# Doubling the inverse of a triangular chunk matrix: where the level mask is applied

## The chip, the cores and the metric

The program runs on one core of a Trainium2 chip. The core has five engines with a queue of their own each: TensorE (PE, matrix products, with PEld for the loading of its left operands), VectorE (DVE), ScalarE (ACT), GpSimd (POOL) and SyncE (SP, which here only issues transfers). Each queue is worked off in order; engines wait for each other through semaphores. The metric is the device time of one launch in microseconds, the median of several runs.

## The reference

A two-layer network is run for 128 context tokens and 256 latent tokens together, 384 in all, in fp32. Each layer is a SwiGLU block, a mixing block and a second SwiGLU block. The mixing block has three branches; the third is a two-directional recurrence with a matrix state per head (8 heads of width 64):

```
def step(S, inp):
    r_t, w_t, kk_t, a_t, k_t, v_t = inp
    sa = jnp.einsum('bhvk,bhk->bhv', S, -kk_t)
    S = S * w_t[:, :, None, :] + sa[..., None] * (kk_t * a_t)[:, :, None, :] + v_t[..., None] * k_t[:, :, None, :]
    return S, jnp.einsum('bhvk,bhk->bhv', S, r_t)
```

Because `sa` depends on the state, the steps inside a chunk of 64 tokens form a linear system with a unit triangular matrix I - L. The kernel builds (I - L)^-1 for each chunk and then steps only from chunk to chunk.

## The kernel before, in words

Most of the time goes into the projections: fp32 weights are split into a high and a low part by ScalarE and VectorE (lines 1620 and 2189) and TensorE makes three passes with them (lines 855 to 857). This case is about the recurrence, which stands in each layer between the attention and the output projection.

It is worked in 4 tiles, j = 0 to 3, of two heads each (one in each half of the 128 partitions). For each of the two directions d there are 6 chunks of 64 tokens (`NQ`), so a tensor of one direction is 128 x 384. Tiles are pipelined by hand: while tile j builds its inverses ("levels"), the chunk scan of tile j-1 (`old`) ends and the operands of tile j+1 (`nxt`) are prepared. The order of every queue is written out in one loop over j per engine, and what runs next to what follows from these orders alone. Tile 0 has no `old`, tile 3 no `nxt`.

The levels of one tile go as follows. `gram` makes the 64 x 64 products; ScalarE copies the part with L, unmasked, into `lt` (line 1861). The inverse of the 2 x 2 diagonal blocks is X = I + (L masked to level 0) (`first_level`, `first_level_done`, lines 2562, 2568, 2571). Then five doublings, n = 1 to 5, each turn the inverse of the diagonal blocks of size 2^n into that of size 2^(n+1): with M the part of L that couples two neighbouring blocks, X <- X + X M X. X is held twice, as it is (`xi`) and transposed (`xts`). Per level n and direction d:

- GpSimd multiplies `lt` by the mask of the level into `ltm` (`mask`, line 2121).
- TensorE multiplies `ltm` by `xi` into a bank (`lx_quads`).
- ScalarE copies the bank into `tl` (`level_lx`, line 1871).
- TensorE multiplies `tl` with `xts` twice, into another bank (`u_quads`) and into the first one (`ut_quads`).
- VectorE adds the two products to `xi` (`add_u`, line 2577) and `xts` (`add_ut`, line 2587; the last one of direction 1 is a copy, line 2585).

The two directions are staggered. On TensorE `level_lx0_u1(j, n)` interleaves the first product of direction 0 with the `u` product of direction 1 from the level before, `level_u0_lx1(j, n)` the `u` product of direction 0 with the first product of direction 1, and the `ut` products stand behind them. One such interleaved group with its `ut` group is called a half-level here. All TensorE work of this stage is recorded at line 1210, the helper `quads`.

Between the adds VectorE's queue has the work of the neighbours: `scan_solve` (line 2608) and `scan_state` (2591) of the old tile, `sum_decays` (2504), `centre_sums`, `prepare_norm` (2496), `prepare_keys` (2522), `prepare_queries` (2531, 2537, 2538) and `prepare_decayed` (2545, 2546) of the next one, and `tile_root` (2634) with what follows for the output of the old one. GpSimd's queue has `decay`, `rate` and `keys` of the next tile between the masks. ScalarE's has the exponentials of the next tile between the copies.

Of the kernel before, what the change touches and what calls it, by code (L numbers as in the profile page):

```python
# [29 lines left out]
TOK = TP + TS  # L30
# [211 lines left out]
def build(nc, I, O):  # L242
# [14 lines left out]
    with glob:  # L257
# [73 lines left out]
        with ExitStack() as mix:  # L331
# [27 lines left out]
            with ExitStack() as ph:  # L359
                sb("gate2_kept", [128, KD, TOK], ctx=ph)  # L360
                lora_w = sb("lora_w", [128, BW], ctx=ph)
                lora_a = sb("lora_a", [128, BW], ctx=ph)
                lora_g = sb("lora_g", [128, BW], ctx=ph)
                vtok = sb("vtok", [128, NB, NQ, CH], ctx=ph)
                with ExitStack() as same:
                    out_lo = sb("out_lo", [128, KD, TOK], F32R, same)
                ar = sb("ar", [128, 2, 2, NQ, 2, CH], ctx=ph)
                btok = sb("btok", [128, 2 * NQ, CH], ctx=ph)
                ktok = sb("ktok", [128, 2 * NQ, CH], ctx=ph)
                xt = sb("xt", [128, 2 * NQ, CH], ctx=ph)  # L370
                xi = sb("xi", [128, 2 * NQ, CH], ctx=ph)
                ltm = sb("ltm", [128, 2 * NQ, CH], ctx=ph)
                guc = sb("guc", [128, 2, TOK], ctx=ph)
                tl = sb("tl", [128, 2 * NQ, CH], ctx=ph)
                kk = sb("kk", [128, TOK], ctx=ph)
                osum = sb("osum", [128, TOK], ctx=ph)
                ksum = sb("ksum", [128, 2, TOK], ctx=ph)
                sg = sb("sg", [128, 2, TOK], ctx=ph)
                aa = sb("aa", [128, 2, TOK], ctx=ph)
                cs = sb("cs", [128, 2, TOK], ctx=ph)  # L380
                zi = sb("zi", [128, 2, TOK], ctx=ph)
                eh = sb("eh", [128, 2, 2, NQ], ctx=ph)
                gg = sb("gg", [128, 2, 2, NQ], ctx=ph)
                gnr = sb("gnr", [128, NCH, 2], ctx=ph)
# [51 lines left out]
        ltm_ready, xt0_ready, xt_ready, xi_t, xi_ready = (  # L436
            sem(n) for n in ("ltm_ready", "xt0_ready", "xt_ready", "xi_t", "xi_ready"))
# [250 lines left out]
        with nc.Fori(0, DEPTH, hint_back_edge=True) as l:  # L688
# [35 lines left out]
            with nc.Block() as block:  # L724
# [111 lines left out]
                def _(pe):  # L836
# [464 lines left out]
                    def lx_ready(j, n, d):  # L1301

                        pe.wait_ge(ltm_ready, 2 * NL * j + 2 * (n - 1) + d + 1)
                        pe.wait_ge(xi_ready, 2 * NL * j + 2 * (n - 1) + d + 1)
# [8 lines left out]
                    def lx_quads(n, d, q):  # L1313
                        return quads(lx_bank(n, d)[:, q * CH:(q + 1) * CH], ltm[:, NQ * d + q, :], xi[:, NQ * d + q, :],
                                     True, True, d == 1)
# [293 lines left out]
                def _(act):  # L1609
# [246 lines left out]
                    def gram(j, p):  # L1856
                        n, bank = 6 * j + p, pb[(p + 2) % 4]
                        if j >= 1 and p == 0:
                            act.wait_ge(ltm_ready, 2 * NL * j)
                        act.wait_ge(gram_done, n + 1)  # L1860
                        done(act.activation(lt[:, 2 * p:2 * p + 2, :],
                                            bank[:, :].rearrange("p (u c) -> p u c", u=2)[:, :, 0:CH], ACT.Copy), lt_ready)
# [5 lines left out]

                    def level_lx(j, n, d):
                        act.wait_ge(tl_done, 2 * NL * j + 2 * (n - 1) + d + 1)  # L1870
                        done(act.activation(tl[:, NQ * d:NQ * d + NQ, :].rearrange("p q s -> p (q s)"), lx_bank(n, d)[:, 0:TOK], ACT.Copy
                                       ), tl_ready)
# [67 lines left out]
                    for j in range(NB):  # L1940
# [25 lines left out]
                        level_lx(j, 1, 0)  # L1966
# [3 lines left out]
                        level_lx(j, 1, 1)  # L1970
# [10 lines left out]
                        level_lx(j, 2, 0)  # L1981
# [3 lines left out]
                        level_lx(j, 2, 1)  # L1985
                        if nxt:
                            key_factor(g0)
                        level_lx(j, 3, 0)
                        if nxt:
                            key_factor(g1)  # L1990
                        level_lx(j, 3, 1)
                        if old:
                            tile_square(s)
                        level_lx(j, 4, 0)
                        if nxt:
                            exp_reads(g1)
                        level_lx(j, 4, 1)
                        if nxt:
                            exp_writes(g1)
                        level_lx(j, 5, 0)  # L2000
# [5 lines left out]
                        level_lx(j, 5, 1)  # L2006
# [41 lines left out]
                def _(pool):  # L2048
# [63 lines left out]
                    def mask(j, n, d):  # L2112

                        if n == 1:
                            pool.wait_ge(lt_ready, 6 * j + 3 * d + 3)
                        at = 2 * NL * j + 2 * (n - 1) + d
                        if at >= 2:
                            pool.wait_ge(tl_done, at - 1)
                        o = CO_LEV + (2 * n + d) * CH
                        u = slice(NQ * d, NQ * d + NQ)  # L2120
                        done(pool.tensor_tensor(ltm[:, u, :], lt[:, u, :], over(cst[:, o:o + CH], NQ), ALU.mult), ltm_ready)  # L2121

# [32 lines left out]
                    for j in range(NB):  # L2155
# [4 lines left out]
                        for n in range(1, NL + 1):  # L2160
                            mask(j, n, 0)
                            mask(j, n, 1)
                            if n == 3 and nxt:
                                rate(2 * j + 2)
                                rate(2 * j + 3)
                            if n == 4 and nxt:
                                keys(2 * j + 2)
                        if nxt:
                            keys(2 * j + 3)
# [10 lines left out]
                def _(dve):  # L2180
# [391 lines left out]

                    def add_u(j, n, d):
# [99 lines left out]
                    for j in range(NB):  # L2673
# [27 lines left out]
                        if old:  # L2701
                            scan_state(s, 2)
                        if nxt:
                            sum_decays(g1)
                        add_u(j, 1, 0)
# [3 lines left out]
                        if nxt:  # L2709
                            centre_sums(g1)  # L2710
                        add_u(j, 1, 1)
                        add_ut(j, 1, 1)
                        add_u(j, 2, 0)
                        if nxt:
                            prepare_norm(j + 1)
                        add_ut(j, 2, 0)
                        add_u(j, 2, 1)
# [3 lines left out]
                        if old:  # L2721
                            tile_share(s)
                        add_u(j, 3, 0)
                        if nxt:
                            prepare_keys(g0)
                        add_ut(j, 3, 0)
                        add_u(j, 3, 1)
                        if nxt:
                            prepare_keys(g1)
                        add_ut(j, 3, 1)  # L2730
                        add_u(j, 4, 0)
                        if nxt:
                            prepare_queries(g0, 0)
                        add_ut(j, 4, 0)
                        add_u(j, 4, 1)
                        if nxt:
                            prepare_queries(g0, 1)
                        add_ut(j, 4, 1)
                        if nxt:
# [92 lines left out]
```

## Time and profile before

| what | value |
|---|---|
| median of 3 runs | 2628.08 us (2625.55 to 2630.35) |
| the profiled execution itself | 2626.99 us |
| its span in the profile | 2622.4 us |
| granted TensorE clock over the span | 0.966 |
| PE, PEld busy | 94%, 88% |
| DVE, ACT, POOL busy | 53%, 40%, 12% |

The share of busy time is a mean over stages with different limits. The recurrence's tiles take from about 742 to 923 us in layer 0 and from about 2032 to 2214 us in layer 1. Layers are counted from 0 here. An idle time in a profile line is put down to the engine that released the wait; "issue" is time in which an engine waited for nothing that the profile shows.

### The profile page before, as it was taken

Reading aid. Unit: us, or ns where it says so; the run is one execution under the profiler, and the core shown is the slowest. Engines: PE = TensorE matmul, PEld = TensorE weight load, DVE = VectorE, ACT = ScalarE, POOL = GpSimd, SP = SyncE. Lnnn points to the kernel's source line nnn. Section 1 sums busy time; section 2 is a strip of 40 time slices with the busy share of each in tenths; the row PEclk is TensorE's granted clock in tenths of the full one; section 3 lists DMA queues with packets and bytes.
Section 4 is the critical chain, followed back from the end, with each engine's and each line's share of the span. In section 5 each row is a group of like instructions: output and inputs, shape, how many; then the busy total and the mean of one; then the engine's idle time right before and its main releaser. Section 6 shows DMA issues by size and latency. Waiting matters only on the chain. (4 is left out here: it accounts for less than half of the span.)

```text
span 2622.4 us, 57613 instructions
## 1 busy us (share of the span) xinstructions
PE 2467.8 (94%) x23782; PEld 2301.2 (88%) x23782; DVE 1377.1 (53%) x2306; ACT 1048.3 (40%) x1705; POOL 327.5 (12%) x316
## 2 busy tenths in 40 slices
PE   5999999999989889999979999999999899899998
PEld 3888989888978888999968899998899788899997
DVE  2333456476487655443353334655765775644434
ACT  3333243355644334332253332434555342343323
POOL 0000032000033304000100001220000342220001
PEclk7999999999999998999989999899999999989999
DMA  8766634333300023446466665343232000334373
GB/s 272 248 218 198 191 95 129 89 91 89 94 15 4 28 64 95 128 124 200 129 209 222 219 195 160 98 118 89 87 89 81 3 4 29 109 96 126 114 224 109
DMA packets 482189, 320.00 MB, mean 122 GB/s; under 512 B 15474, under 2 KB 438920, under 8 KB 481800
## 3 DMA queue, kind: packets, MB, share of 16 engines
q1 hardware_dynamic: 481928, 316.32, 39.7%
q8 instruction: 189, 3.10, 0.5%
q14 instruction: 72, 0.59, 0.1%
HBM read 311.30 MB, written 4.98 MB: 121 GB/s over the span
## 5 line engine op out<-in xcount | busy, mean ns | idle before, releaser
L855 PE MATMUL acc<-xm_hi,w_hi 128*128 128x384 f32 x2352 | 811.4, 345 | 37.7 <-DVE xm_lo L2199 33.5
L857 PE MATMUL acc<-xm_hi,w_lo 128*128 128x384 f32 x2352 | 795.6, 338 | 0.0
L2189 DVE TENSOR_TENSOR w_lo<-raw,w_hi 128x1024 fp32r<-128x1024 f32 (+1 forms) x420 | 522.3, 1244 | 508.1 <-ACT w_hi L1620 499.8
L856 PE MATMUL acc<-xm_lo,w_hi 128*128 128x384 f32 x2320 | 785.0, 338 | 0.0
L1620 ACT ACTIVATE w_hi<-raw 128x1024 fp32r<-128x1024 f32 (+1 forms) x420 | 438.8, 1045 | 283.7 <-PE acc L857 179.5
L855 PEld LDWEIGHTS acc<-xm_hi,w_hi 128*128 128x128 f32 x2352 | 448.9, 191 | 80.5 <-issue 51.8
L857 PEld LDWEIGHTS acc<-xm_hi,w_lo 128*128 128x128 f32 x2352 | 448.4, 191 | 0.0
L856 PEld LDWEIGHTS acc<-xm_lo,w_hi 128*128 128x128 f32 x2320 | 442.9, 191 | 0.5
L855 PE MATMUL acc<-h_hi,w_hi 128*128 128x384 f32 x704 | 242.3, 344 | 7.9 <-DVE w_lo L2189 7.9
L857 PE MATMUL acc<-h_hi,w_lo 128*128 128x384 f32 x704 | 239.7, 340 | 0.0
L856 PE MATMUL acc<-h_lo,w_hi 128*128 128x384 f32 x704 | 239.7, 340 | 0.0
L1651 ACT ACTIVATE sa<-acc 128x384 f32<-128x384 f32 x88 | 43.3, 492 | 449.0 <-PE acc L857 448.8
L855 PEld LDWEIGHTS acc<-h_hi,w_hi 128*128 128x128 f32 x704 | 133.9, 190 | 18.9 <-issue 18.5
L2276 DVE TENSOR_TENSOR hf<-sa,acc 128x384 f32<-128x384 f32 x88 | 48.8, 554 | 162.2 <-PE acc L857 154.6
L856 PEld LDWEIGHTS acc<-h_lo,w_hi 128*128 128x128 f32 x704 | 133.8, 190 | 0.0
L857 PEld LDWEIGHTS acc<-h_hi,w_lo 128*128 128x128 f32 x704 | 133.7, 190 | 0.0
L2075 POOL TENSOR_TENSOR ln_sum<-x 128x384 f32<-128x384 f32 x12 | 17.2, 1430 | 906.9 <-DVE x L2212 906.7
L2121 POOL TENSOR_TENSOR ltm<-lt,cst 128x384 f32<-128x384 f32 x80 | 84.6, 1057 | 143.3 <-PE pb L1210 82.7
L2212 DVE SCALAR_TENSOR_TENSOR x<-acc,modv,x 128x128 f32<-128x128 f32 x88 | 32.7, 413 | 117.1 <-PE acc L857 116.7
L1210 PE MATMUL pb<-xt,tl 64*64 64x64 f32 x1920 | 79.3, 221 | 8.4 <-issue 7.4
L1210 PE MATMUL pb<-xi,ltm 64*64 64x64 f32 x1920 | 76.6, 224 | 9.9 <-DVE xi L2577 5.4
L1210 PEld LDWEIGHTS pb<-xi,ltm 64*64 64x64 f32 x1920 | 65.6, 136 | 16.8 <-issue 8.4
(368 smaller groups left out, 3435.4 us busy)
## 6 DMA issues: line engine op xcount, KB each, us to landing
raw<-in_ffn_w_in SPq DMA_DIRECT2D x179, 512.0 KB, 4.0
modw<-in_w_mod SPq DMA_DIRECT2D x71, 1024.0 KB, 6.1
raw<-in_w_in SPq DMA_DIRECT2D x114, 512.0 KB, 4.2
raw<-in_ffn_w_out SPq DMA_DIRECT2D x64, 512.0 KB, 4.6
raw<-in_ffn_w_out SPq DMA_DIRECT2D x32, 384.0 KB, 3.2
raw<-in_w_up SPq DMA_DIRECT2D x24, 512.0 KB, 3.5
modx<-in_w_mod SPq DMA_DIRECT2D x9, 1024.0 KB, 11.7
raw<-in_w_out SPq DMA_DIRECT2D x16, 512.0 KB, 3.7
```

The costliest lines, as they stand in the source:

```text
L855: pe.matmul(out, lhs[0], rhs[0], start=first, stop=False)
L856: pe.matmul(out, lhs[0], rhs[1], start=False, stop=False)
L857: return pe.matmul(out, lhs[1], rhs[0], start=False, stop=last)
L1210: mm = pe.matmul(out[HALVES[1 - i] if cross else hp], lhs[hp], rhs[hp], start=start, stop=stop, skip_group_check=True)
L1620: done(act.activation(w_hi[:, c % SPL, 0:w], raw[:, c % RAW, 0:w], ACT.Copy), hi_done)
L1651: freed(act.activation(sa[:, j % 2, :], gbank(ka)[:, 0:TOK], ACT.Silu), ka)
L2075: add = lambda out, a, b: pool.tensor_tensor(out, a, b, ALU.add)
L2121: done(pool.tensor_tensor(ltm[:, u, :], lt[:, u, :], over(cst[:, o:o + CH], NQ), ALU.mult), ltm_ready)
L2189: done(dve.tensor_tensor(w_lo[:, c % SPL, 0:w], raw[:, c % RAW, 0:w], w_hi[:, c % SPL, 0:w].bitcast(F32), ALU.subtract), lo_done)
L2212: ins = dve.scalar_tensor_tensor(out=x[:, m, a:b], in0=gbank(key)[:, a:b], scalar=modv[:, 3 * s + 2, m, gi:gi + 1], in1=x[:, m, a:b], op0= ...
L2276: freed(dve.tensor_tensor(hf[:, j % 2, :], sa[:, j % 2, :], gbank(kb)[:, 0:TOK], ALU.mult), kb)
```

## The change

The mask is taken out of the left operand and applied to the product. TensorE multiplies the unmasked `lt` by `xi`; VectorE takes the product from its bank and multiplies it by the level's mask (the transposed one, that of the other direction) while writing `tl`. GpSimd's `mask` and the tensor `ltm` go, and so do ScalarE's `level_lx` copies. What follows in the queues moves up.

```
-                        pe.wait_ge(ltm_ready, 2 * NL * j + 2 * (n - 1) + d + 1)
+                        if n == 1:
+                            pe.wait_ge(lt_ready, 6 * j + 3 * d + 3)
                         pe.wait_ge(xi_ready, 2 * NL * j + 2 * (n - 1) + d + 1)
...
-                        return quads(lx_bank(n, d)[:, q * CH:(q + 1) * CH], ltm[:, NQ * d + q, :], xi[:, NQ * d + q, :],
+                        return quads(lx_bank(n, d)[:, q * CH:(q + 1) * CH], lt[:, NQ * d + q, :], xi[:, NQ * d + q, :],
                                      True, True, d == 1)
...
                         if j >= 1 and p == 0:
-                            act.wait_ge(ltm_ready, 2 * NL * j)
+                            act.wait_ge(tl_done, 2 * NL * j)
...
-                    def level_lx(j, n, d):
-                        act.wait_ge(tl_done, 2 * NL * j + 2 * (n - 1) + d + 1)
-                        done(act.activation(tl[:, NQ * d:NQ * d + NQ, :].rearrange("p q s -> p (q s)"), lx_bank(n, d)[:, 0:TOK], ACT.Copy
-                                       ), tl_ready)
...
-                        for n in range(1, NL + 1):
-                            mask(j, n, 0)
-                            mask(j, n, 1)
-                            if n == 3 and nxt:
-                                rate(2 * j + 2)
-                                rate(2 * j + 3)
-                            if n == 4 and nxt:
-                                keys(2 * j + 2)
-                        if nxt:
+                            rate(2 * j + 2)
+                            rate(2 * j + 3)
+                            keys(2 * j + 2)
                             keys(2 * j + 3)
...
+                    def mask_lx(j, n, d):
+
+                        o = CO_LEV + (2 * n + 1 - d) * CH
+                        dve.wait_ge(tl_done, 2 * NL * j + 2 * (n - 1) + d + 1)
+                        done(dve.tensor_tensor(tl[:, NQ * d:NQ * d + NQ, :], lx_bank(n, d)[:, 0:TOK].rearrange("p (q s) -> p q s", q=NQ),
+                                               over(cst[:, o:o + CH], NQ), ALU.mult), tl_ready)
```

VectorE's new order in a tile, for a tile with `old` and `nxt` (the ten `mask_lx` are the only insertions):

```
 scan_state(s, 2)
+mask_lx(j, 1, 0)
 sum_decays(g1)
+mask_lx(j, 1, 1)
 add_u(j, 1, 0);  scan_solve(s, 3);  add_ut(j, 1, 0);  centre_sums(g1)
+mask_lx(j, 2, 0)
 add_u(j, 1, 1);  add_ut(j, 1, 1)
+mask_lx(j, 2, 1)
 add_u(j, 2, 0);  prepare_norm(j + 1);  add_ut(j, 2, 0)
+mask_lx(j, 3, 0)
 add_u(j, 2, 1);  tile_centre(s);  add_ut(j, 2, 1);  tile_share(s)
+mask_lx(j, 3, 1)
 add_u(j, 3, 0);  prepare_keys(g0);  add_ut(j, 3, 0)
+mask_lx(j, 4, 0)
 add_u(j, 3, 1);  prepare_keys(g1);  add_ut(j, 3, 1)
+mask_lx(j, 4, 1)
 add_u(j, 4, 0);  prepare_queries(g0, 0);  add_ut(j, 4, 0)
+mask_lx(j, 5, 0)
 add_u(j, 4, 1);  prepare_queries(g0, 1);  add_ut(j, 4, 1)
+mask_lx(j, 5, 1)
 prepare_decayed(g0);  scan_start(j);  add_ut(j, 5, 0);  tile_root(s)
```

## Rows read from the trace of the kernel before

**Rows 1.** The page, busy time of each engine over the whole span.
```profile
PE 2467.8 (94%) x23782; PEld 2301.2 (88%) x23782; DVE 1377.1 (53%) x2306; ACT 1048.3 (40%) x1705; POOL 327.5 (12%) x316
```

**Rows 2.** Busy time by windows: stretch, its length, then PE, PEld, DVE, ACT, POOL, clock.
```profile
759.77:786.08 26.31, 22.22 (x834) 20.09 (x831) 21.48 (x39) 12.20 (x25) 13.45 (x14) 1.00 0.02 4
896.79:923.00 26.21, 21.81 (x765) 19.53 (x762) 12.71 (x25) 7.52 (x17) 8.03 (x8) 0.93 0.20 64
813.02:829.29 16.27, 13.04 (x487) 11.51 (x485) 15.04 (x25) 8.71 (x16) 10.16 (x11) 1.00 0.02 5
861.16:876.32 15.16, 12.71 (x488) 11.43 (x486) 13.86 (x25) 8.71 (x16) 10.70 (x11) 1.00 0.02 5
```

**Rows 3.** Chain that ended last, 2093 to 2145 us: start, length, what.
```profile
2102.98 0.87 PE pb L1210 x46
...
2103.94 0.56 DVE xi L2577
...
2116.15 1.15 DVE ar L2531
...
2120.00 0.20 DVE gnr L2634
```

**Rows 4.** Single lines of the kernel: count, duration in ns min/median/max.
```profile
L2568 DVE TENSOR_TENSOR xi<-pb,cst x16: 556/557/559, 754.1 to 2187.5; 128x384 f32<-128x384 f32 x16
...
L1871 ACT ACTIVATE tl<-pb x80: 491/491/493, 760.2 to 2211.3; 128x384 f32<-128x384 f32 x80
...
L2121 POOL TENSOR_TENSOR ltm<-lt,cst x80: 995/1003/1400, 751.1 to 2207.6; 128x384 f32<-128x384 f32 x80
...
L2577 DVE TENSOR_TENSOR xi<-xi,pb x64: 553/554/556, 762.4 to 2209.5; 128x384 f32<-128x384 f32 x64
```

**Rows 5.** Line 1210 on TensorE: idle before it until these (us, times).
```profile
  ACT tl L1871: 13.8, 18
  POOL ltm L2121: 11.4, 19
```

**Rows 6.** Timeline, tile 1 of layer 0: start, length, engine, what, idle before.
```profile
805.99 0.56 DVE L2577 TENSOR_TENSOR xi<-xi,pb 128x384 f32<-128x384 f32 x1 [0.75 <-PE pb L1210]
806.58 0.29 DVE L2608 COPY sas<-acc 128x128 f32<-128x128 f32 x1
...
806.93 0.45 PE L1210 MATMUL acc<-gr,sas 64*64 64x64 f32 x8
```

**Rows 7.** VectorE by line and form, 861.1 to 876.36 us: count, busy, mean ns, idle.
```profile
L2522 DVE TENSOR_TENSOR kt<-kt,cmix 128x384 f32<-128x384 f32 x2 | 1.2, 606 | 0.1
L2531 DVE TENSOR_TENSOR ar<-cmix,cs 128x384 f32<-128x384 f32 x1 | 1.1, 1092 | 0.0
L2545 DVE TENSOR_TENSOR bt<-aa,zi 128x384 f32<-128x384 f32 x1 | 0.6, 648 | 0.0
...
L2546 DVE TENSOR_TENSOR kt<-kt,zi 128x384 f32<-128x384 f32 x1 | 0.6, 557 | 0.0
```

**Rows 8.** Timeline, tile 0 of layer 0, VectorE and TensorE.
```profile
757.50 0.84 DVE L2562 TENSOR_TENSOR xt<-lt,cst 128x384 f32<-128x384 f32 x1
...
762.38 0.55 DVE L2577 TENSOR_TENSOR xi<-xi,pb 128x384 f32<-128x384 f32 x1 [0.31 <-PE pb L1210]
...
765.05 0.56 DVE L2577 TENSOR_TENSOR xi<-xi,pb 128x384 f32<-128x384 f32 x1
...
766.07 0.27 PE L1210 MATMUL pb<-tl,xt 64*64 64x64 f32 x2
...
767.11 0.55 DVE L2577 TENSOR_TENSOR xi<-xi,pb 128x384 f32<-128x384 f32 x1 [0.91 <-PE pb L1210]
...
767.90 0.27 PE L1210 MATMUL pb<-xi,ltm 64*64 64x64 f32 x2 [0.21 <-DVE xi L2577]
...
779.49 0.27 PE L1210 MATMUL pb<-xi,ltm 64*64 64x64 f32 x2
```

**Rows 9.** Timeline, tile 3 of layer 0, TensorE around the middle levels.
```profile
906.90 0.27 PE L1210 MATMUL pb<-xi,ltm 64*64 64x64 f32 x2 [0.21 <-DVE xi L2577]
...
911.01 0.58 PE L1210 MATMUL pb<-xt,tl 64*64 64x64 f32 x6 [2.70 <-issue]
...
911.45 0.32 PE L1210 MATMUL pb<-xi,ltm 64*64 64x64 f32 x2
...
918.54 0.27 PE L1210 MATMUL pb<-xi,ltm 64*64 64x64 f32 x2 [0.21 <-DVE xi L2577]
```

More of the change, by code:

```diff
@@ L371, in build @@
                 xi = sb("xi", [128, 2 * NQ, CH], ctx=ph)
-                ltm = sb("ltm", [128, 2 * NQ, CH], ctx=ph)
                 guc = sb("guc", [128, 2, TOK], ctx=ph)
@@ L435, in build @@
         lt_ready = sem("lt_ready")
-        ltm_ready, xt0_ready, xt_ready, xi_t, xi_ready = (
-            sem(n) for n in ("ltm_ready", "xt0_ready", "xt_ready", "xi_t", "xi_ready"))
+        xt0_ready, xt_ready, xi_t, xi_ready = (
+            sem(n) for n in ("xt0_ready", "xt_ready", "xi_t", "xi_ready"))
         tl_done, tl_ready, u_done, ut_done = (sem(n) for n in ("tl_done", "tl_ready", "u_done", "ut_done"))
@@ L1965, in _ @@
                         copy_tok(j, 1, 0)
-                        level_lx(j, 1, 0)
                         copy_tok(j, 1, 1)
@@ L1969, in _ @@
                             scan_right(s, 3)
-                        level_lx(j, 1, 1)
                         if nxt:
@@ L1980, in _ @@
                             scan_out(s)
-                        level_lx(j, 2, 0)
                         if nxt:
@@ L1984, in _ @@
                             exp_halves(g0)
-                        level_lx(j, 2, 1)
                         if nxt:
                             key_factor(g0)
-                        level_lx(j, 3, 0)
                         if nxt:
                             key_factor(g1)
-                        level_lx(j, 3, 1)
                         if old:
                             tile_square(s)
-                        level_lx(j, 4, 0)
                         if nxt:
                             exp_reads(g1)
-                        level_lx(j, 4, 1)
                         if nxt:
                             exp_writes(g1)
-                        level_lx(j, 5, 0)
                         if nxt:
@@ L2005, in _ @@
                             tile_std(s)
-                        level_lx(j, 5, 1)
                         if not nxt:
@@ L2110, in _ @@
                     affine_x(0)
[L2112 to L2121, printed above, removed]
                     def decay(g):
@@ L2702, in _ @@
                             scan_state(s, 2)
+                        mask_lx(j, 1, 0)
                         if nxt:
                             sum_decays(g1)
+                        mask_lx(j, 1, 1)
                         add_u(j, 1, 0)
@@ L2710, in _ @@
                             centre_sums(g1)
+                        mask_lx(j, 2, 0)
                         add_u(j, 1, 1)
                         add_ut(j, 1, 1)
+                        mask_lx(j, 2, 1)
                         add_u(j, 2, 0)
@@ L2716, in _ @@
                         add_ut(j, 2, 0)
+                        mask_lx(j, 3, 0)
                         add_u(j, 2, 1)
@@ L2722, in _ @@
                             tile_share(s)
+                        mask_lx(j, 3, 1)
                         add_u(j, 3, 0)
@@ L2726, in _ @@
                         add_ut(j, 3, 0)
+                        mask_lx(j, 4, 0)
                         add_u(j, 3, 1)
@@ L2730, in _ @@
                         add_ut(j, 3, 1)
+                        mask_lx(j, 4, 1)
                         add_u(j, 4, 0)
@@ L2734, in _ @@
                         add_ut(j, 4, 0)
+                        mask_lx(j, 5, 0)
                         add_u(j, 4, 1)
@@ L2738, in _ @@
                         add_ut(j, 4, 1)
+                        mask_lx(j, 5, 1)
                         if nxt:
```

## The prediction, made before the changed kernel was run

> **What bounds the kernel now.** I read the page first: TensorE is busy 94% of the span, VectorE 53%, GpSimd 12% [rows 1]. That says that the kernel as a whole is TensorE's, and that GpSimd and ScalarE have room; it says nothing about the recurrence, the only stage that the change touches. So the second view is busy time by windows, laid over the levels of single tiles. In tile 1 VectorE is busy 15.04 of the 16.27 us from the add of level 2 to `tile_root`, in tile 2 it is 13.86 of 15.16 us, while TensorE has 13.04 and 12.71 [rows 2]. With 25 instructions and 0.03 us between two of them (an add of 0.56 us is followed after 0.59 us [rows 6]), 0.75 us of VectorE's rest is mere spacing, so it truly idles 0.5 us in either stretch. The third view, the chain that ended last, confirms it: in tile 1 of layer 1 it leaves TensorE at 2102.98 us, goes to VectorE at 2103.94 and stays there through `tile_root` at 2120.00 [rows 3]. So in tiles 1 and 2 the second half of the levels is bound by VectorE's queue. Tile 0 and tile 3 have fewer neighbours in the queue (VectorE 21.48 of 26.31 and 12.71 of 26.21 us [rows 2]); they are bound by the trips between the engines.
>
> **What the change does to each engine.** TensorE's products keep their number and size: `lt` has the shape of `ltm`. GpSimd loses 80 masks of 1.00 us and ScalarE 80 copies of 0.49 us [rows 4]. Neither engine bounds anything here, so their own time is worth nothing; what counts is that somebody waits for them. TensorE idled 11.4 us in all until `ltm` came and 13.8 us until `tl` came, over 8 tiles [rows 5]. VectorE gains 80 instructions. The trace has their like: a product from a bank with a constant spread over 6 chunks, 0.557 us, never over 0.559 [rows 4]. With its spacing one costs 0.59 us, 5.9 us per tile. Below this it cannot go by any row, and there is no row above it.
>
> **Contention, for the change.** `kt<-kt,cmix` takes 606 ns in the mean and `ar<-cmix,cs` 1092 ns, where an instruction of their form takes 557 ns [rows 7]. The slow ones run beside GpSimd's products; the adds from a bank never do worse than 556 ns [rows 4]. In tile 2 the excess is 2 x 49 + 535 + 91 = 0.72 us [rows 7]. Tile 1 has the same 25 instructions and 1.18 us more busy time (15.04 - 13.86 [rows 2]), so 1.9 us. GpSimd keeps `rate` and `keys`, which run beside the same lines; I let a fifth of the excess stay and give back 1.5 us in tile 1 and 0.6 us in tile 2. The bounds are none of it and all of it.
>
> The Trainium skill (SBUF — State Buffer, "SBUF: two separate sides") says that a VectorE instruction with two SBUF inputs and a GpSimd one that reads SBUF take one port pair as an exclusive lock, held for the whole instruction. By that rule the new masks, which read a bank, slow nothing, and each of the ten GpSimd masks of a tile could have held up a VectorE instruction for its whole length. The trace agrees on who is slowed; how long is in the two excesses above, and the rule's own result is under (c).
>
> **Tiles 1 and 2, the dense stretch.** Seven of a tile's ten masks, from `mask_lx(j, 2, 1)` to `mask_lx(j, 5, 1)`, stand in the stretch in which VectorE hardly rests: 7 x 0.59 = 4.1 us. Off it go 0.5 us of true idle time, and the contention. Behind each add there are usually two other instructions before the next mask (1.18 us), and TensorE's answer takes 1.04 us from start to the add (766.07 to 767.11) after some 0.24 us from the add's end to TensorE's start (767.66 to 767.90) [rows 8], so new waits are a few hundredths. Ahead of the stretch `mask_lx(j, 1, 1)` stands before `scan_solve(s, 3)`, and TensorE takes `sas` up 0.06 us after it is there (806.87 to 806.93 [rows 6]): 0.6 us more. `mask_lx(j, 1, 0)` and `mask_lx(j, 2, 0)` lie beside TensorE's work on the rates and the old tile's sums. Tile 1: 4.1 - 0.5 - 1.5 + 0.6 = 2.7 us. Tile 2: 4.1 - 0.5 - 0.6 + 0.6 = 3.6 us. What GpSimd's and ScalarE's late results cost TensorE in these tiles is inside the stretch that VectorE fills anyhow, so removing it gives nothing on top.
>
> **Tile 0.** Three masks now stand before the add at 765.05: 1.8 us, less the 0.31 us idle at 762.38, the 0.46 us between that add's end and TensorE's start at 766.07 (0.22 of it beyond the usual 0.24), and some 0.3 us that the 0.84 us product at 757.50 gives back towards 0.557: about 1.0 us late at 766.07 [rows 4, 8]. From there to the half-level at 779.49 there are six half-levels in 13.42 us, 2.24 each [rows 8]. Each now makes the trip: 1.04 on TensorE, mask 0.59, add 0.56, 0.24 to TensorE = 2.43 us. So 6 x 0.19 = 1.1 us. Together 2.1 us.
>
> **Tile 3.** The trip lengthens by 0.59 us where TensorE waits for the add, as at 906.90 and 918.54 [rows 9]. Every other half-level has the old tile's sums or the next state on TensorE, which take part of it back, and the 2.70 us stop at 911.01 [rows 9] probably ends at about the same moment. I take 1.0 us, between 0 and 4 x 0.59 = 2.4.
>
> **What else moves.** ScalarE's exponentials start earlier; nobody is late for them. GpSimd's `keys` wait for VectorE's `prepare_keys` as before. ScalarE's first `gram` copy of a tile waits for `tl_done` instead of the last mask, both long past. Transfers are no part of it (4 and 5 GB/s in the levels of tiles 0 to 2, the last number of [rows 2]), and behind the stage TensorE is the bound again, so what is lost stays lost.
>
> **Sum.** 2.7 + 3.6 + 2.1 + 1.0 = 9.4 us per layer, two layers 18.8 us, rounded down to 18. The profiled execution took 2626.99 us, 1.1 below the median of 2628.08, so the forecast is 2645 by it and 2646 against the median.
>
> **Rivals.**
> (a) The stops of TensorE are not sheltered. The rows have one of 2.70 us [rows 9], which I let end at its old moment; if one like it fell on the path anew in each layer, 2 x 2.7 us come on top: 2651. For it: "issue" hangs on no engine. This is the forecast's own upper range.
> (b) TensorE's clock. It was granted 1.00 in the levels of tiles 0 to 2, 0.93 in tile 3 behind the long stop [rows 2, 9], where a product took 0.32 us instead of the 0.27 or less of the others. In the dense stretch TensorE's load falls from 13.04 of 16.27 us to 13.04 of some 19. If it drops to the lower of its levels of 1.2 and 2.4 GHz in all tiles, a 1.04 us pass takes up to 0.5 us more, 7 passes in each of 3 tiles and 2 layers = 21 us: 2667. Against: waits of 1 us and less left it at 1.00.
> (c) The other side: late inputs were the bound. If TensorE's waits for `ltm` and `tl`, 25.2 us [rows 5], all lay on the path, and the new masks fell into VectorE's idle time, the kernel becomes faster, down to 2603. It decides at the point where VectorE has 0.59 us to spare in each half-level. For it: VectorE idles 4.8 and 13.5 us in the levels of tiles 0 and 3 [rows 2]. Against: in tiles 1 and 2, 0.5 us stands against 4.1. A second way to this side: each GpSimd mask holds one VectorE instruction back for its 1.00 us [rows 4]; ten per tile against 5.9 us of new masks, 8 tiles, make 33 us, 2595. Against it stands the excess of 0.7 and 1.9 us, where 10 would have to be seen. (This is where the port rule of the Trainium skill, SBUF — State Buffer, "SBUF: two separate sides", would lead if every mask met such an instruction.)
> (d) The idle time takes most of it: masks cost only their dense part less all contention in tiles 1 and 2, (4.1 - 0.5 - 1.9) + (4.1 - 0.5 - 0.7) = 4.6, and nothing elsewhere: 9 us, 2637; with still more shelter, no change to be measured.
> That the change doesn't do what it says I leave out: each removed and added instruction is in the diff, and no product shrinks or grows.
>
> **Chances.** Forecast with (a), 2638 to 2656: 0.72. (d), 2633 to 2638: 0.08; (b), 2656 to 2670: 0.08; no measurable change: 0.07; (c): 0.05, of which 0.01 is its second way. The range is 2635 to 2658. About 0.2% (5 us) can be told from nothing; slower 0.88, same 0.07, faster 0.05.
>
> **What would show it.** Right: the chain of the changed kernel stays on VectorE through tiles 1 and 2, VectorE's true idle time there is near zero, `ar<-cmix,cs` falls towards 0.56 us, the new line takes 0.557 us with 80 instances, and the distance from the first half-level of a tile to the next tile's `gram` grows by 2 to 4 us in tiles 0 to 2. Wrong: TensorE waits for `tl` no longer than before and tiles keep their length, or the added time stands in projections.

## The result and the profile after

The changed kernel takes 2651.78 us (median of 3 runs, 2646.75 to 2652.45) against 2628.08 us: ratio 1.0085, 95% interval 1.0069 to 1.010. It is 23.7 us slower; forecast were 18. The profiled execution took 2652.45 us with a span of 2647.6 us and the same granted clock as before, 0.966.

Engines on the page of the kernel after (it answers to [rows 1]):
```profile
PE 2467.7 (93%) x23782; PEld 2298.8 (87%) x23782; DVE 1411.0 (53%) x2386; ACT 1009.0 (38%) x1625; POOL 241.3 (9%) x236
```
TensorE has the same work to 0.1 us. GpSimd gave up 86 us and ScalarE 39, VectorE got 34: by the sum of busy times the change is a clear gain. The time went the other way. Below, "before" and "after" stand for the two kernels.

Busy time by windows (stretch, its length, PE, PEld, DVE, ACT, POOL, clock, DMA share, GB/s). The stretch runs from the start of `level_u0_lx1(j, 2)` on TensorE to the product behind `tile_root`, in tiles 1 and 2 of layer 0. First the kernel before, then after (compare [rows 2]):
```profile
811.99:829.71 17.72, 14.49 (x547) 12.89 (x548) 15.39 (x27) 8.71 (x16) 10.16 (x11) 1.00 0.02 4
860.12:876.70 16.58, 14.13 (x548) 12.77 (x549) 14.18 (x27) 8.71 (x16) 10.70 (x11) 1.00 0.02 5
```
```profile
817.36:836.83 19.47, 14.38 (x547) 12.74 (x548) 17.24 (x33) 4.15 (x8) 4.26 (x6) 1.00 0.01 3
868.25:887.73 19.48, 14.16 (x548) 12.66 (x549) 17.24 (x33) 4.15 (x8) 4.26 (x6) 1.00 0.01 3
```
TensorE's busy time hardly moves and its clock stays at 1.00. VectorE has seven instructions more, the masks. (The counts show six, because the windows of before also hold the first 0.18 and 0.14 us of the instruction behind their end.) Without that piece VectorE's busy time grows by 2.03 us in tile 1 and by 3.20 in tile 2, and the stretch by 1.75 and 2.90; the small rest came out of time in which VectorE had been idle. Both tiles now take the same time, 19.47 and 19.48 us. They had differed by the contention that tile 1 suffered more of.

The chain that ended last, tile 1 of layer 1, kernel after (start, length, what; it answers to [rows 3]):
```profile
2120.74 0.93 PE pb L1209 x48
2121.76 0.57 DVE tl L2545
2122.35 0.56 DVE xi L2552
...
2131.86 0.57 DVE tl L2545
2132.45 0.57 DVE xi L2552
2133.04 0.43 DVE gg L2505
...
2135.85 0.57 DVE ar L2499
...
2137.05 0.57 DVE tl L2545
2137.64 0.57 DVE bt L2513
...
2139.74 0.20 DVE gnr L2609
```
The chain leaves TensorE at 2121.67 and lies on VectorE for 18.2 us, where it was 16.3 us in the kernel before. Seven of its pieces are the new line (2121.76, 2124.18, 2127.13, 2129.49, 2131.86, 2134.67, 2137.05). `ar<-cmix,cs`, 1.15 us in [rows 3], is down to 0.57 us.

The new line alone, and what TensorE's line 1209 (1210 before) idled for, over all tiles; they answer to [rows 4] and [rows 5]:
```profile
L2545 DVE TENSOR_TENSOR tl<-pb,cst x80: 556/558/559, 762.0 to 2237.0; 128x384 f32<-128x384 f32 x80
  PE pb L1209: 32.4, 39
...
  DVE xi L2552: 55.0, 70
  issue: 28.1, 57
  DVE tl L2545: 24.1, 29
```
The 25.2 us of waiting for GpSimd's `ltm` and ScalarE's `tl` are gone, and 24.1 us of waiting for VectorE's `tl` stand in their place. The larger move is in the waits for VectorE's `xi`, 55.0 us here. In the kernel before they were:
```profile
  DVE xi L2577: 8.1, 24
```

To see where the time entered, I matched TensorE's 23,782 products of the two profiled executions one by one and took by how much each starts later. Of the 25 us at the end, 1.4 are there ahead of the recurrence of layer 0 (the spread of the runs), 9.9 enter in its four tiles, 3.25 at the boundary between the layers, 10.9 in the tiles of layer 1, and -0.5 elsewhere. By tile:

| us per tile | forecast | after, layer 0 | after, layer 1 |
|---|---|---|---|
| tile 0 | 2.1 | 3.3 | 2.8 |
| tile 1 | 2.7 | 2.4 | 2.1 |
| tile 2 | 3.6 | 3.9 | 3.9 |
| tile 3 | 1.0 | 0.3 | 2.0 |
| sum | 9.4 | 9.9 | 10.9 |

So the two stages hold 20.8 us where 18.8 were forecast for them, and 3.25 us more come at a place of which the forecast says nothing. A second profile of the same kernel, matched in the same way, has 10.1 us in the tiles of layer 0 and 12.8 in those of layer 1, so the sum over the two stages differs by 2 us between these two executions.

### The profile page after: what moved, and what is told of

Its sections match the earlier page's. It is cut to its first block and busy times, and to the rows that moved or that the text cites. A ratio compares the mean times of both kernels' runs of the same rounds, so it can differ in the third digit from the quotient of the medians.

```text
span 2647.6 us, 57397 instructions
## 1 busy us (share of the span) xinstructions
PE 2467.7 (93%) x23782; PEld 2298.8 (87%) x23782; DVE 1411.0 (53%) x2386; ACT 1009.0 (38%) x1625; POOL 241.3 (9%) x236
## 5 line engine op out<-in xcount | busy, mean ns | idle before, releaser
L1209 PE MATMUL pb<-xi,lt 64*64 64x64 f32 x1920 | 75.4, 223 | 21.8 <-DVE xi L2552 18.0
L1209 PEld LDWEIGHTS pb<-xi,lt 64*64 64x64 f32 x1920 | 64.3, 136 | 30.5 <-DVE xi L2552 22.5
L1209 PEld LDWEIGHTS pb<-xt,tl 64*64 64x64 f32 x1920 | 68.0, 136 | 8.2 <-DVE tl L2545 4.2
```

What stands on the lines that cost most here:

```text
L1209: mm = pe.matmul(out[HALVES[1 - i] if cross else hp], lhs[hp], rhs[hp], start=start, stop=stop, skip_group_check=True)
```

## The experiments

The theory: in tiles 1 and 2 VectorE's queue is the bound, so each instruction added there costs its own 0.59 us, and one removed gives it back until something else is late. The main rival, from the result: the time comes from somewhere else (the shorter queues of ScalarE and GpSimd, or waits of TensorE) and agrees by chance. In the tables by tile "shift" is taken as above.

**Each mask twice.** After, with every new instruction issued a second time:
```
+                        link(dve.tensor_tensor(tl[...], lx_bank(n, d)[...], over(cst[:, o:o + CH], NQ), ALU.mult))
                         done(dve.tensor_tensor(tl[...], lx_bank(n, d)[...], over(cst[:, o:o + CH], NQ), ALU.mult), tl_ready)
```


> The changed kernel with each masking instruction of VectorE done twice in a row (same result). VectorE's queue theory: 80 more places of 0.59 us, of which at least the seven of the dense part count in full in each tile and the trips of tiles 0 and 3 lengthen by 0.59 each: 2651.8 plus 33 to 47, 2685 to 2699. Rival, most of the loss is not in VectorE's queue but in ScalarE's or TensorE's stops and in chance: plus less than 15, below 2667. In tile 0 of either layer TensorE's stops put down to issue (0.45 and 0.86 us inside half-levels of the changed kernel) should shrink or vanish if a later result shelters them, as the prediction assumed; if they stay, they are always on the path.

Measured: 2686.62 us (2683.37 to 2692.16), ratio 1.0218 (1.0198 to 1.0238). Window of tile 1 as above:
```profile
822.00:845.38 23.38, 14.24 (x548) 12.66 (x549) 20.90 (x40) 4.16 (x8) 4.25 (x6) 1.00 0.01 4
```
Seven more instructions, 3.66 us more of VectorE and 3.91 us more length. The second 80 masks cost 34.8 us (2686.62 - 2651.78), 0.44 us each out of 0.59, where the first 80 had cost 23.7 with all that was saved beside them. The clock is still 1.00 with VectorE busy for 20.9 and TensorE for 14.2 of 23.4 us. In this window the slope is VectorE's, as the theory has it.

**The copies on VectorE, the masks left on GpSimd.** After's order of VectorE, but a plain copy, and `ltm` as before:
```
-                        done(dve.tensor_tensor(tl[...], lx_bank(n, d)[...], over(cst[:, o:o + CH], NQ), ALU.mult), tl_ready)
+                        done(dve.tensor_copy(tl[...], lx_bank(n, d)[:, 0:TOK]), tl_ready)
```


> One half of the change alone: VectorE takes the product from its bank by a plain copy, at the places where the changed kernel masks it; GpSimd keeps its masks as before. Result unchanged. If what costs time is the ten places in VectorE's queue, and GpSimd's masks were worth their contention (1.9 us in tile 1, 0.7 in tile 2, about 1.2 in tile 0, per layer): the changed kernel's 2651.8 plus 2 x 3.8 = about 2659 (2655 to 2664). Rival, contention is worth nothing: 2652. Second question, the 3.2 us at the layer boundary (about 1320 to 1345 us) by which the changed kernel fell back outside the stage: if it hangs on ScalarE's queue without the 40 copies per layer, it is here too (ScalarE's queue is that of the changed kernel); if it is chance, it need not be.

Measured: 2652.89 us (2649.09 to 2657.11), ratio 1.0099 (1.0078 to 1.012). That is level with after, not 7 us above it. Windows of tiles 1 and 2:
```profile
816.23:835.45 19.22, 14.15 (x547) 12.74 (x548) 16.99 (x33) 4.15 (x8) 10.34 (x11) 1.00 0.02 3
866.87:886.10 19.23, 14.17 (x549) 12.75 (x550) 16.99 (x33) 4.16 (x8) 10.33 (x11) 1.00 0.01 3
```
GpSimd is busy 10.3 us again, with all its masks, and yet VectorE needs 16.99 us, even 0.25 less than after (there `gg` takes 0.42 us instead of 0.17, beside GpSimd's `keys`). So in tiles 1 and 2 the contention would have gone without dropping GpSimd's masks; the new order and timing of VectorE's queue are enough. (The next experiment shows that in the old order dropping the masks takes most of it away too.) What changed is who starts first. In the kernel before, tile 1, the second of two masks began at 817.90 and VectorE's `kt` 0.30 us behind it:
```profile
816.81 2.09 POOL L2121 TENSOR_TENSOR ltm<-lt,cst 128x384 f32<-128x384 f32 x2
818.20 1.11 DVE L2522 TENSOR_TENSOR kt<-kt,cmix 128x384 f32<-128x384 f32 x1
```
In the kernel with the copies `kt` began 0.01 us ahead of the mask, and GpSimd had the delay, 2.48 us for two masks instead of 2.09:
```profile
826.23 0.56 DVE L2507 TENSOR_TENSOR kt<-kt,cmix 128x384 f32<-128x384 f32 x1
826.24 2.48 POOL L2106 TENSOR_TENSOR ltm<-lt,cst 128x384 f32<-128x384 f32 x2
```
In tile 0 the masks do cost time: its shift is 4.95 and 4.48 us in the two layers (after 3.65 and 3.12, counted from the first half-level). One VectorE line there, first this kernel, then after:
```profile
764.05 1.24 DVE L2501 TENSOR_TENSOR zi<-cs,sg 128x384 f32<-128x384 f32 x1
```
```profile
766.29 0.56 DVE L2484 TENSOR_TENSOR zi<-cs,sg 128x384 f32<-128x384 f32 x1
```
And GpSimd beside the first of them, in the kernel with the copies:
```profile
763.81 1.06 POOL L2106 TENSOR_TENSOR ltm<-lt,cst 128x384 f32<-128x384 f32 x1 [1.29 <-PE pb L1210]
```
The product began 0.24 us behind the mask and ended 0.42 us after it. The Trainium skill (SBUF — State Buffer, "SBUF: two separate sides") says that such a VectorE instruction, with two SBUF inputs, and a GpSimd one that reads SBUF exclude each other for a whole instruction. The trace agrees on which instructions hold each other up, and that the one that began first runs on. The hold is a little shorter than a whole instruction: `zi` ended 0.42 us behind the mask and `kt` of the kernel before 0.41 us behind its own, where each takes 0.56 us alone. A copy from a bank is never slowed (`tl` 557 to 559 ns over 80 instances).

**No masks, VectorE's queue as before.** Before, with `lt` as the left operand, no GpSimd masks, and ScalarE's copy multiplied by 0, so that the doublings add nothing (this leaves them out of the result):
```
-                        done(act.activation(tl[...], lx_bank(n, d)[:, 0:TOK], ACT.Copy), tl_ready)
+                        done(act.activation(tl[...], lx_bank(n, d)[:, 0:TOK], ACT.Copy, scale=0.0), tl_ready)
```


> The other half alone: GpSimd's masks are dropped and nothing takes their place. ScalarE copies the product with a scale of 0, so the doublings add nothing: the level masks and the doublings' effect are left out of the computation, every instruction of TensorE, VectorE and ScalarE is there. If GpSimd's masks cost their contention and TensorE's waits for ltm off VectorE's dense part: 2628 less 7 to 12 us, 2616 to 2621. Rival (c) of the prediction, late inputs were the bound: less 20 or more, below 2608. If neither mattered: 2628. At the layer boundary ScalarE's queue is that of the kernel before, so no extra stop there by the theory that it hangs on the copies.

Measured: 2624.29 us (2620.11 to 2628.19), ratio 0.9985 (0.9975 to 0.9995): 4.4 us gained, less than expected. Tile 1:
```profile
810.63:827.70 17.07, 14.58 (x547) 12.95 (x548) 14.33 (x27) 8.71 (x16) 4.56 (x6) 1.00 0.02 4
```
Without the pieces of the next instruction at the ends of the two windows (0.18 us in before, 0.54 here) VectorE saves 1.42 us of contention, the stretch only 0.65. Rival (c), by which the waits for `ltm` were on the path with 11.4 us, would want more than twice the 4.4 us.

Not all of the 4.4 us is shown to come from the stage. In the profiled pair, 7.6 us apart, the matched products put 3.0 us in the tiles of layer 0, none in those of layer 1 (0.2 us lost), and 3.9 us in the projections behind layer 0's tiles, which the edit does not touch. There TensorE was granted more of its clock (0.95, where before had 0.93 and the two profiles of after 0.92 and 0.93). The two lines are of before and of the fastest version below, of which the same holds:
```profile
930.00:1100.00 170.00, 157.58 (x1114) 153.60 (x1113) 89.00 (x133) 66.50 (x99) 32.27 (x28) 0.93 0.34 98
928.00:1098.00 170.00, 157.66 (x1137) 153.39 (x1134) 90.38 (x136) 69.28 (x104) 33.89 (x28) 0.95 0.35 101
```
Whether that difference of clock is chance or follows from the edits is open. By the tiles alone, what the change removes from GpSimd, and the waits for `ltm` with it, is worth about 3 us.

**The same products without new VectorE work.** The masks can go without a replacement: X is block diagonal at each level, so X L X and X M X agree in the blocks that M fills, and there X itself is still zero; VectorE need only write those blocks. The adds become predicated copies with the level's mask as predicate; ScalarE's copies stay. The last half-level, whose result is copied whole, keeps one mask.
```
-                        done(dve.tensor_tensor(mine, mine, u_bank(n, d)[:, 0:TOK], ALU.add), xi_ready)
+                        done(dve.copy_predicated(xi[...], over(cst[:, o:o + CH], NQ).bitcast(mybir.dt.uint32), u_bank(n, d)[...]), xi_ready)
```


> Same result by another way: unmasked left operands, ScalarE copies the unmasked product, and VectorE does not add the level's update but copies it, under the level's mask, over the places that it concerns (these are zero until then), as a predicated copy instead of the add; the last update of direction 1, whose halves are crossed, keeps a mask on VectorE. One VectorE instruction more per tile instead of ten, no GpSimd mask. If a predicated copy from a bank takes as long as the add (0.55 us): x2 plus at most 8 x 0.59 = 4.7 us, 2616 to 2626, faster than both kernels. If it takes twice as long (1.1 us): 14 of them in the dense part of tiles 1 and 2, 4 such tiles, 4 x 14 x 0.55 = 31 us more, 2650 or over.

Measured: 2627.61 us (2624.89 to 2630.2), ratio 0.9997 (0.9988 to 1.0007), the kernel before. VectorE by line and form (count, busy us, mean ns, idle before):
```profile
L2583 DVE COPY_PREDICATED xt<-cst,pb 128x384 f32<-128x384 uint32 x72 | 42.6, 591 | 7.9 <-PE pb L1209 5.0
L2571 DVE COPY_PREDICATED xi<-cst,pb 128x384 f32<-128x384 uint32 x64 | 37.6, 587 | 44.8 <-PE pb L1209 44.0
```
A predicated copy takes 0.59 us where the add took 0.554: 136 of them by 0.035 us are 4.8 us of VectorE, and one mask per tile comes to it, which would account for the 3.3 us that this kernel takes more than the one before it. In the profiled pair its tiles lose 2.9 us against before and the projections behind layer 0 win 4.0. Unmasked products by themselves cost nothing, as the kernel without masks shows, so the loss in the stage hangs on VectorE's instructions. (The loss at the boundary of the layers is another matter, see below.)

**The decay moved to GpSimd.** After, with `prepare_keys` and `prepare_decayed` of the next tile (six VectorE instructions a tile) on the engine that the change had freed:
```
-                        if nxt:
-                            prepare_keys(g0)
...
+                            for g in (2 * j + 2, 2 * j + 3):
+                                rate(g)
+                                keys(g)
+                                decayed(g)
```


> The changed kernel with six VectorE instructions per tile and three tiles per layer (prepare_keys and prepare_decayed of the next tile) moved to GpSimd, which the change has relieved; same result. Four of the six stand ahead of tile_root. VectorE's queue theory: in tiles 1 and 2 it rests 0.2 us in 17, so four places of 0.59 us come back there, 2.4 us per tile, 4 such tiles, and about as much in tile 0 where keys stand in the trip (1 to 2 us), less what GpSimd's reads slow on VectorE: 2651.8 less 8 to 13, 2639 to 2644. If the trips between the engines bound these tiles as well, less than 4 us come back. If GpSimd is late with its products of 1.0 us each, TensorE's gram waits for them and the time rises over 2652.

Measured: 2645.13 us (2643.61 to 2647.27), ratio 1.0067 (1.0051 to 1.0082), beside 2651.45 for after. Tile 1:
```profile
817.21:835.92 18.71, 14.03 (x547) 12.64 (x548) 15.54 (x30) 4.15 (x8) 10.25 (x12) 1.00 0.01 4
```
VectorE is 2.09 us less busy (1.70 by the windows, of which this one holds 0.39 us of the next instruction) and the stretch only 0.76 us shorter; VectorE's true idle time rose from 0.17 to 1.21 us. Behind the queue lies the trip mask, product, add, which the masks have lengthened as well: in two half-levels VectorE now waits 0.50 and 0.64 us for TensorE. So of the 2.4 us that four places take, 0.8 came back in this tile, and over the whole kernel 6.3 us where 8 to 13 were expected.

**Both together, on top of the kernel before.** Predicated adds and the decay on GpSimd:


> The same move in x3, the kernel without any level mask on GpSimd and with predicated copies for the adds; same result. x3 was as fast as the kernel before (2627.6 against 2628.7). VectorE's queue theory: tiles 1 and 2 lose up to four places, 2.4 us each, 4 tiles: 2618 to 2622. The theory that TensorE's stops put down to issue (3.9, 0.9 and 1.4 us in tiles 0, 1 and 2 of x3, more than in any slower kernel and none in x4) set a floor: what VectorE gives back turns into such stops, and the time stays within 2624 to 2628 with more stops in the trace.

Measured: 2621.62 us (2617.26 to 2624.96, 9 runs), ratio 0.9976 (0.9966 to 0.9986). It beats both kernels. Tile 1:
```profile
813.52:829.50 15.98, 14.51 (x548) 12.90 (x549) 12.37 (x24) 7.54 (x15) 10.95 (x12) 1.00 0.01 4
```
1.74 us shorter than before with 3.3 us less of VectorE (again without the pieces at the windows' ends). TensorE is busy for 14.51 of 15.98 us, so little more can come off this tile by way of VectorE. Over the whole kernel 5.3 us came of it. In layer 0 the same stretch of tile 2 is even 0.5 us longer than before (17.11 against 16.58), and TensorE's stops (below) took back a part. By the matched products 2.6 us were won in the tiles of layer 0 and none in those of layer 1; 3.8 us are again in the projections behind layer 0, at the higher clock shown above.

**ScalarE's queue filled up again.** ScalarE waits at the boundary of the layers, ahead of its table load. After, with a 128x1 ScalarE instruction at each place from which a copy was removed:
```
+                    def level_lx(j, n, d):
+                        act.wait_ge(lt_ready, 6 * j + 1)
+                        link(act.activation(padt[:, 0:1], eps[:, 0:1], ACT.Copy))
```


> The changed kernel with a tiny ScalarE instruction (128 x 1) where each of the 40 copies per layer stood, nobody waits for it; same result. In the four kernels seen so far ScalarE's wait at the layer boundary gave 3.0 to 3.4 us more where the copies are gone (changed kernel, x1, x4) and 0 to 0.4 where they are there (x2, x3). If that wait hangs on how many instructions ScalarE's queue has: the extra 3.2 us go, 2651.8 becomes 2648.5, stage and tiles unchanged. If it hangs on the work of ScalarE or is chance: 2651.8 and the 3 us stay.

Measured: 2646.43 us (2645.04 to 2647.88), ratio 1.0071 (1.0057 to 1.0085). After, run again beside it:

> The changed kernel once more, on the same chip, as the base for x5 and x7. 2651.8 (2649 to 2654); the gain of about 20.8 us in the stage and 3.2 us at the layer boundary again; if the 3.2 us were chance they may be absent.

Measured: 2651.45 us (2647.49 to 2651.99), ratio 1.0086 (1.0073 to 1.010). ScalarE's timeline at the boundary (start, length, idle before), in order the kernels before, after, with 40 fillers per layer, and with 12:
```profile
1336.15 1.28 ACT L1634 ACT_TABLE_LOAD   x1 [8.43 <-PEq L2801]
```
```profile
1350.43 1.28 ACT L1634 ACT_TABLE_LOAD   x1 [11.65 <-issue]
```
```profile
1343.97 1.28 ACT L1635 ACT_TABLE_LOAD   x1 [8.97 <-PEq L2801]
```
```profile
1342.88 1.28 ACT L1635 ACT_TABLE_LOAD   x1 [8.80 <-PEq L2803]
```
The two layers are one loop at run time, with a barrier of all engines at its end (line 2801). Before, TensorE's queue is the last to reach it, and ScalarE goes on when it does. After, nothing that the profile shows holds ScalarE, and it comes 3 us later. The filler takes this away: the shift across the boundary is 3.25 us in after, 3.04 in its second profile, and -0.00 with 40 fillers. (The fastest version has 2.0 us there with a wait of only 9.24: ahead of the boundary its TensorE clock was 0.50 for 5.5 us, where before had 0.69.) All twelve kernels go one way: 8.4 to 9.2 us in the eight whose queue is at most 28 instructions per layer shorter than before, or longer, and 11.4 to 12.0 us in the four in which it is 40 shorter.

Whether the wait grows with each missing instruction or is a step was asked with other counts of the same filler, one execution each:

> The kernel after with 12 tiny ScalarE instructions per layer (3 per tile) instead of the 40 of x5; nothing is left out. What is read is ScalarE's wait ahead of its table load at the layer boundary, 8.4 us with the full queue of before and 11.4 to 12.0 us with 40 instructions less. If the wait grows with each instruction that the queue is shorter (3.0 us over 40, 0.075 us each), it is 11.6 - 12 x 0.075 = 10.7 us here. If it is a step (some place in the queue that is either reached or not), it is 8.4 to 9.2 or 11.4 to 12.0 us and nothing between.

> As x9, with 24 tiny ScalarE instructions per layer (6 per tile). Growing with each missing instruction: 11.6 - 24 x 0.075 = 9.8 us for ScalarE's wait at the layer boundary. A step: 8.4 to 9.2 or 11.4 to 12.0 us.

> As x5, with two tiny ScalarE instructions at each of the ten places of a tile, 80 per layer, 40 more than ScalarE's queue has in the kernel before. Growing with each missing instruction, and falling on past the length of before: the wait would be 8.6 - 40 x 0.075 = 5.6 us, unless another engine comes last at the boundary, which would hold it at 8.4 to 9 us. If the wait is a sawtooth over the length of the queue, it can be back above 11 us. If only a shorter queue costs, it is 8.4 to 9.2 us.

Measured: waits of 8.80, 8.72 and 8.57 us (whole kernels 2644.36, 2650.46 and 2646.33 us). It is a step, and it lies between 28 and 40 instructions fewer; a longer queue wins nothing. The Trainium skill (Runtime: NRT & Kernel Launch, "Instruction fetch mechanics") says that a taken branch whose target is outside the pages at hand makes the engine fetch them first, which could make a step of this kind at the end of that loop. That the stop is this fetch is not shown by any run here.

## Why the prediction was right, and where not

- **Bound by VectorE's queue in tiles 1 and 2: right, and shown.** The chain stays on VectorE through seven masks, its true idle time fell from 0.5 to 0.17 us, and doubling the masks adds VectorE's own time. The terms 2.7 and 3.6 us per tile met 2.1 to 2.4 and 3.9.
- **Mask 0.557 us, 0.59 with its spacing: right,** 556 to 559 ns over 80 instances.
- **Half a microsecond ahead of the stretch, in front of `scan_solve`: right.** Kernel after, timeline of tile 1 (it answers to [rows 6]):
```profile
810.77 0.56 DVE L2545 TENSOR_TENSOR tl<-pb,cst 128x384 f32<-128x384 f32 x1 [0.26 <-PE pb L1209]
811.36 0.55 DVE L2552 TENSOR_TENSOR xi<-xi,pb 128x384 f32<-128x384 f32 x1
811.95 0.29 DVE L2583 COPY sas<-acc 128x128 f32<-128x128 f32 x1
...
812.29 0.45 PE L1209 MATMUL acc<-gr,sas 64*64 64x64 f32 x8 [0.54 <-DVE sas L2583]
```
  TensorE, which in [rows 6] took `sas` up without idling, now stands 0.54 us for it.
- **Contention, 1.5 and 0.6 us back: a little too small, and the cause only half told.** VectorE's own work in the windows of before, without the piece at their end, is 15.21 and 14.04 us. Seven masks of 0.557 us make that 19.11 and 17.94; it has 17.24, so 1.87 and 0.70 us came back. The prediction's excess of 0.7 us in tile 2, on which its 1.9 us for tile 1 rests, left out `gg` (0.40 us there instead of 0.17); with it they are 0.95 and 2.1 us. Its cause, the dropped GpSimd masks [rows 7], is real: dropping them in the old order gave back 1.42 us in tile 1. But two of the four instructions slowed there (`kt` 0.95 and `ar` 1.15 us) ran beside GpSimd's `keys`, which stay, and the kernel that keeps the masks lost nothing to them. What counts is which instruction starts first beside which.
- **Tile 0, 2.1 us: the term that was mis-sized.** The start was 0.7 us late (768.17 against 766.07, less the 1.4 that were there before), for 1.0 forecast. The six half-levels took 15.95 us instead of 13.42, so 2.5 us for the 1.1 forecast. TensorE's waits in them, kernel after (it answers to [rows 8]; idle before in brackets):
```profile
768.17 0.45 PE L1209 MATMUL pb<-tl,xt 64*64 64x64 f32 x3 [0.73 <-DVE xi L2552]
...
770.64 0.27 PE L1209 MATMUL pb<-xi,lt 64*64 64x64 f32 x2 [0.67 <-DVE xi L2552]
...
775.43 0.27 PE L1209 MATMUL pb<-xi,lt 64*64 64x64 f32 x2 [0.67 <-DVE xi L2552]
...
776.69 0.27 PE L1209 MATMUL pb<-xi,lt 64*64 64x64 f32 x2 [0.45 <-issue]
778.42 0.27 PE L1209 MATMUL pb<-tl,xt 64*64 64x64 f32 x2 [0.70 <-DVE xi L2552]
780.71 0.27 PE L1209 MATMUL pb<-xi,lt 64*64 64x64 f32 x2 [0.67 <-DVE xi L2552]
782.14 0.21 PE L1209 MATMUL pb<-tl,xt 64*64 64x64 f32 x1 [0.86 <-issue]
784.12 0.27 PE L1209 MATMUL pb<-xt,tl 64*64 64x64 f32 x2 [0.48 <-DVE xi L2552]
```
  Half-levels start at 768.17, 770.64, 773.14, 775.43, 778.42, 780.71 and 784.12. The four without a stop take 2.47, 2.50, 2.29 and 2.29 us, 2.39 in the mean, and the 2.43 of the forecast was good. The two with one take 2.99 and 3.41. The mistake is in what was compared: 2.43 is a trip without stops, while the mean of 2.24 that stood for the kernel before held three of them. They are these:
```profile
769.69 0.62 PE L1210 MATMUL pb<-xt,tl 64*64 64x64 f32 x15 [0.64 <-issue]
...
773.31 0.21 PE L1210 MATMUL pb<-tl,xt 64*64 64x64 f32 x1 [0.53 <-issue]
...
777.99 0.27 PE L1210 MATMUL pb<-tl,xt 64*64 64x64 f32 x2 [0.86 <-issue]
```
  So the forecast silently let 2.03 us of stops vanish, and only 0.72 did. This is the mechanism of rival (a), stops that are not sheltered, in tile 0 instead of tile 3.
- **Tile 3, 1.0 us between 0 and 2.4: held,** with 0.3 and 2.0 us. Its long stop shrank as assumed, from 2.70 us [rows 9] to 1.63 in layer 0, and it is 1.09 in layer 1:
```profile
922.84 0.27 PE L1209 MATMUL pb<-xi,lt 64*64 64x64 f32 x2 [1.63 <-issue]
...
2225.84 0.27 PE L1209 MATMUL pb<-xi,lt 64*64 64x64 f32 x2 [1.09 <-issue]
```
- **"What else moves": wrong.** It counted ScalarE's 40 removed copies per layer at nothing, since nobody waited for ScalarE in the tiles. They moved the place where ScalarE stands at the layer boundary, 400 us later, and that cost 3.25 us. The prediction named time added outside the stage as a sign against it, and to this extent the sign is there.
- **The rivals.** (a) named 2651 us, and 2651.78 were measured, but that is luck: its stops of 2.7 us in tile 3 did not come, and most of what is over the forecast entered at the boundary. (b) falls: the clock is 1.00 in every window of tiles 1 and 2, even with doubled masks. (c) falls in both its ways: the kernel without the 11.4 us of waits for `ltm` gained 4.4 (the waits for `tl`, 13.8 us, were not taken out alone); and the excess that its second way put at 10 us per tile was 2.1 us in tile 1, of which dropping the masks gave back 1.42. (d) falls: tiles 0 and 3, in which it wanted nothing, hold 8.4 us.
- **The sum.** Of the 5.7 us between 18 and 23.7, the profiled executions put 2.0 in the two stages (20.8 against 18.8, tile 0 too small by 1.9 over both layers) and 3.25 at the boundary. Within the two stages that tile 1 was 0.9 too large and tiles 2 and 3 together 0.9 too small is again luck. The 0.8 us that was rounded away comes to it; that this makes 6.05 lies in the profiled pair, which is 25.5 us apart where the medians are 23.7.

## What to carry to other kernels

Before moving work to an engine, ask in each stage whose queue the chain of waits runs through; an engine that is busy 53% over the kernel can be 87% busy in the one place where the work lands, and there an instruction costs its full length. When a stop-free estimate replaces a measured mean, take the stops out of the mean first. And freeing GpSimd of 86 us was worth 4.4 us by itself, by the medians: such room pays when work of the bound engine moves into it, as the 6.3 us of the kernel with the decay on GpSimd show.

## What the hardware showed unexpectedly

- **Stops of TensorE that no engine causes.** Summed over the levels of one tile, the stops above 0.15 us put down to "issue" are, for tiles 0 to 3 of layer 0: 2.4, 0.7, 0 and 4.0 us in the kernel before; 1.3, 0.3, 0 and 2.3 after; 0, 0, 0 and 0.6 with doubled masks; 2.8, 0.3, 0 and 2.5 without masks; 2.9, 0.4, 1.3 and 2.8 in the fastest version. In the second profile of after they are 0.8, 0.5, 0 and 1.8 us, so single figures vary between executions. The slower the levels run, the fewer stops there are, as if instructions of these many small products reached TensorE at a limited pace and any time won is partly spent waiting for them. This is an inference from five kernels' totals; no run isolated it, and it stays open. It fits that tile 1 of the two kernels that gained became shorter by less (0.65 and 1.74 us) than VectorE's work did (1.42 and 3.3 us).
- **The boundary step** of ScalarE, 8.4 to 9.2 against 11.4 to 12.0 us, set by the number of instructions in its queue, as 128x1 fillers bring it back. Its cause is open.
- **Who holds whom.** Where a VectorE instruction with two SBUF inputs met a GpSimd product, the one that began first kept its length and the other was delayed: `kt` by 0.55 us when it began 0.30 us behind a mask, the mask by 0.40 us (1.40 instead of 1.00) when it began 0.01 us behind `kt`. By the profile's spans in these two kernels, VectorE's held products of 128x384 ended 0.41 to 0.43 us behind GpSimd's, of their own 0.56 us, and GpSimd's held ones 0.86 us behind VectorE's, of their own 1.00: so some 0.14 us of an instruction seem not to be held up (an estimate from these spans).
- **A predicated copy from a bank** of 128x384 fp32 takes 587 to 592 ns in the mean, against 554 for an add of the same size.
